# Inherited waits in place of stage barriers, and head pairs in one score product, in a hybrid attention, convolution and mixture-of-experts block

## What was changed

The four barriers are gone. A list records which buffer holds which stretch of the arena; when a stage lays a buffer over it, the buffer inherits the last write and the reads of whatever lay there, and so waits for those alone. In the second pass the first group makes v before q and k, and the zeroing of the q tile stands behind v. A score step has two matrix products of 256 columns (both heads of a pair, which share their keys) where it had four of 128. In the group of dilation 1, every second bank goes to the accumulator on ACT and not on DVE. In the merge the two gate products stand ahead of the two branch products.

```diff
+        space = []
+
+        def take(bufs, lo, hi):
+            old = [x for x in space if x[0] < hi and lo < x[1]]
+            for b in bufs:
+                inherit(b, [x[2] for x in old if x[2] is not b])
+            for x in old:
+                space.remove(x)
+                for a_, z_ in ((x[0], min(x[1], lo)), (max(x[0], hi), x[1])):
+                    if a_ < z_:
+                        space.append((a_, z_, x[2]))
+            for b in bufs:
+                space.append((lo, hi, b))
+
...
             else:
                 b_wqkv = b_wqkv_next
-                S.barrier(skip=b_xin + b_xn4)
-
-            if u > 0:
                 b_q = Buf("q")
-                for b in b_xin:
-                    b_q.r[id(b.sem)] = (b.sem, b.cnt)
-                zero_q(b_q)
+            take([b_ab], 172 * KB, 184 * KB)
             S.dma("sp", lambda e: e.dma_start(out=ab_sb, in_=abias_d.rearrange("p (a b) -> p a b", a=6)), writes=[b_ab], sembuf=b_ab)
             acc_od = view(128 * KB, [128, 4, U], F32)
-            b_acc_od = Buf("acc_od")
+            b_acc_od, b_acc_odh = Buf("acc_od"), Buf("acc_odh")
             NSL = 4
             pTs = [view(A3 + i * KB, [128, 512], BF16) for i in range(NSL)]
             Ssb = [view(A3 + 4 * KB + i * 2 * KB, [128, 512], F32) for i in range(NSL)]
...
             b_wcv = [Buf("wcv%d" % i) for i in range(2)]
+            take([b_k], 92 * KB, 108 * KB)
+            take([b_v], 108 * KB, 124 * KB)
+            for i in range(NSL):
+                take([b_pT[i]], (160 + i) * KB, (161 + i) * KB)
+                take([b_Ssb[i]], (164 + 2 * i) * KB, (166 + 2 * i) * KB)
             if u > 0:
-                for b in b_xin + b_xn4:
-                    for d in (b_k, b_wcv[0]):
-                        d.r[id(b.sem)] = (b.sem, b.cnt)
+                take([b_acc_od, b_acc_odh], 128 * KB, 160 * KB)
+                for i in range(2):
+                    take([b_wcv[i]], (184 + 6 * i) * KB, (190 + 6 * i) * KB)
...
+                def do_q():
+                    for c in range(2):
+                        for tb in range(4):
+                            if u > 0 or g > 0:
+                                q_block(bw, c, tb, pbn[0] % 4)
+                                pbn[0] += 1
...
+                def do_k():
+                    precast(1)
...
+                def do_v():
+                    precast(1)
...
+                if u > 0 and g == 0:
+                    do_v()
+                    take([b_q], 64 * KB, 80 * KB)
+                    zero_q(b_q)
+                    do_q()
+                    do_k()
+                else:
+                    do_q()
+                    do_k()
+                    do_v()
...
-                    for h in range(4):
-                        fns.append(lambda e, h=h, bk=bk, ks=ks, qs=qs: e.matmul(
-                            banks[bk][:, h * 128:(h + 1) * 128], lhsT=k_sb[:, h // 2, sl_(ks, dil)],
-                            rhs=q_sb[:, h // 2, h % 2, sl_(qs, dil)], start=True, stop=True))
+                    for c in range(2):
+                        fns.append(lambda e, c=c, bk=bk, ks=ks, qs=qs: e.matmul(
+                            banks[bk][:, c * 256:(c + 1) * 256].rearrange("p (a n) -> p a n", a=2), lhsT=k_sb[:, c, sl_(ks, dil)],
+                            rhs=q_sb[:, c, :, sl_(qs, dil)], start=True, stop=True))
                     S.op("pe", fns, reads=[b_k, b_q], writes=[pb[bk]])
...
-                        if g == 0:
+                        if g == 0 and j % 2 == 1:
+                            S.op("act", lambda e: e.copy(out=dst, in_=src), reads=[pb[nb]], writes=[b_acc_odh])
+                        elif g == 0:
                             S.op("dve", lambda e: e.tensor_copy(out=dst, in_=src), reads=[pb[nb]], writes=[b_acc_od])
                         else:
-                            S.op("dve", lambda e: e.tensor_tensor(out=dst, in0=dst, in1=src, op=ALU.add), reads=[pb[nb]], writes=[b_acc_od])
+                            S.op("dve", lambda e: e.tensor_tensor(out=dst, in0=dst, in1=src, op=ALU.add), reads=[pb[nb], b_acc_odh], writes=[b_acc_od])
 
...
                     emit_rest(i)
                     if i % 8 == 7:
                         precast(1)
-            S.barrier()
 
             attn_T = view(A3, [128, 2, U], BF16)
             ybT = view(A1, [128, 6, U], BF16)
             b_attn, b_yb = Buf("attn_T"), Buf("ybT")
+
+            take([b_attn], 160 * KB, 168 * KB)
+            take([b_yb], 64 * KB, 88 * KB)
...
+            for i in range(2):
+                take([b_c1[i]], (88 + 2 * i) * KB, (90 + 2 * i) * KB)
+                take([b_u[i]], 92 * KB + i * 8256, 92 * KB + (i + 1) * 8256)
+            take([b_cg[0]], 108 * KB + 512, 110 * KB + 512)
+            take([b_cg[1]], 182 * KB, 184 * KB)
+            take([b_cge], 110 * KB + 512, 110 * KB + 528)
+            take([b_wout], 111 * KB, 127 * KB)
+            for i in range(2):
+                take(b_bun[i], bo[i], bo[i] + 6 * KB)
...
             conv_out(*its[-1], len(its) - 1)
-            S.barrier()
 
             mrg = view(128 * KB, [128, 8, U], BF16)
+            b_mrg = [Buf("mrg%d" % i) for i in range(4)]
+            take(b_mrg, 128 * KB, 160 * KB)
...
+            take(b_bun[2], bo[2], bo[2] + 6 * KB)
+            take([b_sq], 191 * KB, 193 * KB)
+            for i in range(4):
+                take([b_gt[i]], (88 + 2 * i) * KB, (90 + 2 * i) * KB)
...
                     if it4 in (26, 28, 30):
                         k = (it4 - 26) // 2
-                        if u + 1 < NU:
-                            for ev in [b_xt[k].w] + list(b_xt[k].r.values()):
-                                b_xin[k].r[id(ev[0])] = ev
+                        take([b_xin[k]], (96 + 4 * k) * KB, (100 + 4 * k) * KB)
                         load_xin(k)
                     it4 += 1
+                    S.op("pe", [lambda e, dc=dc: e.matmul(banks[bG0][:, :], lhsT=wg_b[sl][:, 0, dc, :], rhs=hT[:, dc, oblk],
+                                                          start=(dc == 0), stop=(dc == 7)) for dc in range(8)],
+                         reads=[b_bun[sl][0], b_hT[ob0 // 512]], writes=[pb[bG0]])
+                    S.op("pe", [lambda e, dc=dc: e.matmul(banks[bG1][:, :], lhsT=wg_b[sl][:, 1, dc, :], rhs=hT[:, dc, oblk],
+                                                          start=(dc == 0), stop=(dc == 7)) for dc in range(8)],
+                         reads=[b_bun[sl][0], b_hT[ob0 // 512]], writes=[pb[bG1]])
                     S.op("pe", [lambda e, h=h: e.matmul(banks[bYA][:, :], lhsT=wao_b[sl][:, h, :], rhs=attn_T[:, h, blk],
                                                         start=(h == 0), stop=(h == 1)) for h in range(2)],
                          reads=[b_bun[sl][1], b_attn], writes=[pb[bYA]])
                     S.op("pe", [lambda e, c=c: e.matmul(banks[bYB][:, :], lhsT=wco_b[sl][:, c, :], rhs=ybT[:, c, blk],
                                                         start=(c == 0), stop=(c == 5)) for c in range(6)],
                          reads=[b_bun[sl][2], b_yb], writes=[pb[bYB]])
-                    S.op("pe", [lambda e, dc=dc: e.matmul(banks[bG0][:, :], lhsT=wg_b[sl][:, 0, dc, :], rhs=hT[:, dc, oblk],
-                                                          start=(dc == 0), stop=(dc == 7)) for dc in range(8)],
-                         reads=[b_bun[sl][0], b_hT[ob0 // 512]], writes=[pb[bG0]])
-                    S.op("pe", [lambda e, dc=dc: e.matmul(banks[bG1][:, :], lhsT=wg_b[sl][:, 1, dc, :], rhs=hT[:, dc, oblk],
-                                                          start=(dc == 0), stop=(dc == 7)) for dc in range(8)],
-                         reads=[b_bun[sl][0], b_hT[ob0 // 512]], writes=[pb[bG1]])
...
-            S.barrier()
...
+
+            for i in range(3):
+                take([b_h2T[i]], (160 + 2 * i) * KB, (162 + 2 * i) * KB)
+            take([b_sq], 191 * KB, 193 * KB)
+            for i, o in enumerate((184, 186, 188, 193, 195)):
+                take([b_xn4[i]], o * KB, (o + 2) * KB)
+            for i, o in enumerate((64, 68, 72, 76)):
+                take([b_xin[3 + i]], o * KB, (o + 4) * KB)
+            if u + 1 < NU:
+                for i in range(4):
+                    take([b_xt[i]], (166 + 4 * i) * KB, (170 + 4 * i) * KB)
+            else:
+                take([b_r], 80 * KB, 96 * KB)
+                take([b_r], 166 * KB, 180 * KB)
 
             def p4_wout(ot):
                 for half in range(2):
@@ -962,6 +1034,8 @@
                         p1.trans(ot // 2)
                     if ot == 6:
                         b_wqkv = b_wqkv_next = [Buf("wqkv_%d" % j) for j in range(3)]
+                        for j in range(3):
+                            take([b_wqkv[j]], (80 + 4 * j) * KB, (84 + 4 * j) * KB)
                         load_qkv(0)
             assert len(early) <= 28, len(early)
             p4_router(NT_OWN - 1)
```

(69 more changed lines are left out.)

## The program it belongs to

```python
h = rmsnorm(x, g_mix)                                  # (4, 8192, 1024)
proj = h @ w_in
q, k, v, bg, cg, xin, gate_logits = split(proj)
# attention: 3 groups of 4 heads (64 wide), dilations 1, 4, 16;
# a query sees 64 keys on each side, in steps of the dilation, with ALiBi
for g in range(3):
    o[g], s[g] = dilated_window_attention(q[:, :, g], k[:, :, g], v[:, :, g], window[g], dilation[g])
y_a = (sum_g of o[g] weighted by its softmax denominator) @ w_attn_out
y_b = (bg * conv3(cg * xin)) @ w_conv_out              # depthwise, 768 channels
gates = sigmoid(gate_logits + b_gate)
x = x + (gates[0] * y_a + gates[1] * y_b) @ w_out
h2 = rmsnorm(x, g_ffn)
x = x + top-2 experts (of 8, in the best of 4 groups) of SwiGLU(h2)   # 32 experts, width 512
out = rmsnorm(x, g_final)
```

## The kernel as it stood

| | before |
|---|---|
| median of the runs | 2364.26 us |
| profiled execution | 2352.03 us |
| its span, slowest core | 2350.5 us |
| busy PE / DVE / ACT / POOL | 1914.4 / 1162.8 / 702.8 / 395.6 us |
| chain that ended last, by engine | PE 73%, DMA 12%, DVE 6%, issue 5%, ACT 2% |

### Profiler output for the unedited kernel

One profiled execution on the slowest core, in us unless ns is written; L12 is line 12 of the kernel. 1 busy time (PEld: TensorE's weight loads), 2 busy tenths in 40 slices (PEclk: granted clock), 3 DMA queues, 4 the chain that ended last, 5 costly groups with the idle time before them and its releaser, 6 DMA issues.

```text
span 2350.5 us, 40143 instructions; the slowest of 8 cores (2329.3 to 2350.5 us)
## 1 busy us (share of the span) xinstructions
PE 1914.4 (81%) x11833; PEld 1002.5 (43%) x11833; DVE 1162.8 (49%) x1575; ACT 702.8 (30%) x1131; POOL 395.6 (17%) x668
## 2 busy tenths in 40 slices
PE   5789999989998889999989996299899999992000
PEld 2546564434444546564444443144444444441000
DVE  5566255654445366255644347534334334343555
ACT  5444232123336254233112233222222222221111
POOL 3200000011102100000000001233333333331111
PEclk8899968999999999968999998599999999996555
DMA  8899748673239699738562135399999978976998
GB/s 239 172 118 119 98 66 122 110 129 76 54 107 286 124 120 121 102 62 135 105 124 33 22 129 204 87 262 269 273 251 263 275 219 225 244 201 195 330 333 312
DMA packets 89806, 394.67 MB, mean 168 GB/s; under 512 B 19320, under 2 KB 23672, under 8 KB 68608
## 3 DMA queue, kind: packets, MB, share of 16 engines
q0 software_dynamic: 48848, 186.81, 46.4%
q1 hardware_dynamic: 40752, 205.29, 26.0%
HBM read 725.31 MB, written 158.86 MB: 376 GB/s over the span
## 4 chain that ended last, share of the span: by engine, by line
PE 73%; DMA 12%; DVE 6%; issue 5%; ACT 2%; SPq 1%; POOL 0%; DVEq 0%; POOLq 0%; ACTq 0%
PE bank L170 52%; PE bank L161 21%; DMA arena<-z_rows 7%; DVE arena L170 6%; ACT arena L170 2%; DMA arena<-x 2%; DMA arena<-xn_rows,arena 2%; DMA x_rows<-arena 1%; DMA arena<-w_conv_in 1%; SPq L170 1%; DMA arena<-w_qkv 0%; DVEq L152 0%; POOL arena L170 0%; DMA z_rows<-arena 0%; POOL stat_c L170 0%
## 5 line engine op out<-in xcount | busy, mean ns | idle before, releaser
L170 PE MATMUL bank<-arena 128*128 128x512 bf16 (+4 forms) x7128 | 1272.9, 340 | 104.9 <-DVE arena L170 67.5
L170 PEld LDWEIGHTS bank<-arena 128*128 128x128 bf16 (+1 forms) x7128 | 648.1, 109 | 710.4 <-issue 219.1
L170 DVE TENSOR_TENSOR arena<-arena,bank 128x512 f32<-128x512 f32 (+2 forms) x407 | 290.4, 718 | 622.1 <-PE bank L161 321.9
L161 PE MATMUL bank<-arena 128*128 x2280 | 541.3, 381 | 27.5 <-issue 21.6
L161 PEld LDWEIGHTS bank<-arena 128*128 128x128 bf16 x2280 | 215.2, 98 | 270.2 <-issue 75.6
L170 ACT COPY arena<-bank 128x512 f32<-128x512 f32 (+2 forms) x251 | 141.0, 562 | 427.3 <-PE bank L161 209.1
L170 ACT ACTIVATE arena<-arena 128x1024 bf16<-128x1024 f32 (+3 forms) x162 | 143.6, 905 | 323.6 <-DVE arena L170 294.1
L170 DVE TENSOR_TENSOR arena<-bank,arena 128x512 f32<-128x512 f32 x258 | 172.0, 688 | 96.2 <-PE bank L170 53.7
L170 PE MATMUL bank<-ident_bf,arena 128*128 128x128 bf16 x1780 | 152.3, 228 | 65.8 <-ACT arena L170 40.6
L170 DVE CAST arena<-bank 128x512 bf16<-128x512 f32 (+4 forms) x122 | 82.1, 673 | 250.2 <-PE bank L170 173.4
L170 PEld LDWEIGHTS bank<-ident_bf,arena 128*128 128x128 bf16 x1780 | 126.4, 102 | 127.1 <-issue 75.1
(11 more groups left out here) (50 smaller groups left out, 694.2 us busy)
## 6 DMA issues: line engine op xcount, KB each, us to landing
arena<-w_bf SPq DMA_DIRECT2D x95, 2048.0 KB
arena<-w_experts POOLq DMA_DIRECT2D x95, 1024.0 KB
w_bf<-w_experts POOLq DMA_DIRECT2D x64, 1024.0 KB, 13.6
arena<-x SPq DMA_DIRECT2D x80, 512.0 KB, 8.0
arena<-z_rows SPq DMA_DIRECT2D x32, 1024.0 KB, 20.1
x_rows<-arena SPq DMA_DIRECT2D x32, 512.0 KB, 4.8
arena<-x_rows SPq DMA_DIRECT2D x32, 512.0 KB, 17.1
out<-arena SPq DMA_DIRECT2D x32, 512.0 KB, 15.9
```

The source lines that it names most:

```text
L161: ins = getattr(e, name)(*a, **{x: (v.fn() if x in late else v) for x, v in k.items()})
L170: ins = getattr(e, name)(*a, **k)
```

## Expected

The prediction took PE to bound the two passes, with gains where it is idle or slow. Products 22, group 1 6 and barriers 23 us sum to 51 us, so 2364 becomes 2313 us, range 2290 to 2345.

## Timing with the edit

Change in run time: -0.87%.

The changed kernel takes 2347.34 us (median of 7 runs, 2335.11 at the lowest), the kernel before 2361.59 us (median of 7, 2356.39 at the lowest). The ratio of their undisturbed runs is 0.9913, with a 95% interval of 0.9889 to 0.9936: 20 us, or 0.9%, less, and 26 to 15 us by the interval. Forecast were 51 us and a time of 2313 us. Three of the seven runs of the changed kernel (one die at a granted clock of 0.83 to 0.85 and not 0.90) and two of the seven before took 91 to 113 us longer than the fastest; the ratio leaves them out, and the others have medians of 2339.87 and 2360.85 us. The median of all seven lies 2 us above the stated range of 2290 to 2345 us.

The account below looks back on a forecast made before the run.

Parts of the forecast that it names:

- Paired products: Group 3's steps, PE-bound: two score products fewer fall from 1.65 to 1.3 us a step, 11 us a pass, 22 us in all.
- the price of one more product: Group 3's score products: of 0.28 us each, about 0.17 us is what one more product with strided weights costs.
- Group 1's share for ACT: Group 1's DVE-bound steps: 8 of 48 DVE instructions go to ACT, 3 us a pass counted, 6 us in all.
- The waits in a pass: PE's idle time before convolution and merge, 8 us a pass gained, and before the output stage, 1 us of 3.3.
- what the prediction feared: End of the pass: transfers that start earlier run into loads; part of the case ending at about 2366 us.
- The start of pass 2: Pass boundary: of 2.4 us idle at the q tile and some 4 us of barrier waits, 5 us gained.
- The experts: The expert stage after the two passes: its 900 us stay as they are.
- The strongest way to the other side: Groups 1 and 2: idler PE drops to clock 0.50, steps go from 1.0 to 1.3 us, 4 x 10 us lost.

## Looking back

### Why the prediction named the right side and more than twice the gain

**The main cause of what was measured.** The kernel got 20 us faster because PE no longer stands still between the stages of a pass: from the last exp of group 3 to the output stage's first router product it is 25.5 us faster in the two passes together. (Here and below, what a stage gained is the difference of the two traces, as the mean of the eight cores.) PE's wait before the convolution, 3.0 to 3.1 us on every core, is gone; that before the merge fell from 6.0 or 6.1 us to 1.5 or 1.6 us; that before the output stage, 2.8 to 3.3 us, is gone. That makes some 10.6 us in each pass, and the low clock behind the waits comes on top (below).

Between the two kernels these places differ in the barrier, the waits that stand in for it, and in the merge the gates' products ahead of the branches'. No run changes one of them alone, but the traces let the merge's 4.5 us be divided. The last convolution output on DVE is what the branch products need. First the kernel before, core 1, from the chain of work that ended last (start, us, what; "issue" is time for which the profile shows no wait), then PE and DVE of the changed kernel in the same place:

```profile
502.11 0.70 DVE arena L170
502.80 0.91 issue
503.71 8.26 PE bank L170 x24
```

```profile
487.71 7.93 PE L170 MATMUL bank<-arena 128*128 128x512 bf16 x36
...
496.21 0.69 DVE L170 TENSOR_TENSOR arena<-arena,bank 128x512 bf16<-128x512 f32 x1 [0.17 <-DVE arena L170]
...
497.15 3.18 PE L170 MATMUL bank<-arena 128*128 128x512 bf16 x14 [1.51 <-DVE arena L170]
```

The output is ready at 502.80 and at 496.90. PE went on 0.9 us after it where the barrier stood, and goes on 0.25 us after it now: 0.65 us are the lighter wait's. The other 3.9 us are 18 products of 0.216 us (16 of the gates, 2 of the attention branch, among the 36 of the row) that now run while DVE finishes. With the inherited waits and the old order only the 2 of the attention branch could have run there, and PE would still have waited some 5 us (an estimate: 1.51 + 16 x 0.216). So the barrier's end alone is worth about 1 us at the merge and 3 us at each of the two other places; the 3.5 us of the gates need both the new order and the barrier gone. Whether PE's clock would have fallen behind a wait of 5 us, no run shows.

**Paired products: forecast 22 us, measured 1.4 us. This step failed, and it is the shortfall.** The prediction subtracted from the 0.28 us of a product with 128 columns the time of 128 columns at 1.2 GHz, and called the remaining 0.17 us the price of one more product. That remainder isn't a price of the product; it belongs to the columns. (The 0.28 us, busy time over count, was itself too high: the products start 0.24 us apart.) PE's timeline at the start of each group's steps shows it, core 1, first the kernel before (16 products of 128 columns in groups 1 and 2; the row of group 3 holds 16 and four small ones):

```profile
119.52 1.05 PE L170 MATMUL bank<-arena 128*128 128x128 bf16 x16 [0.75 <-DVE arena L170]
...
202.28 2.05 PE L170 MATMUL bank<-arena 128*128 128x128 bf16 x16 [1.01 <-DVE arena L170]
...
311.46 4.35 PE L170 MATMUL bank<-arena 128*128 128x128 bf16 x20 [1.01 <-DVE arena L170]
```

and the changed one (8 products of 256 columns, and in group 3's row four small ones besides):

```profile
120.80 1.03 PE L170 MATMUL bank<-arena 128*128 128x256 bf16 x8 [0.74 <-DVE arena L170]
...
198.10 2.00 PE L170 MATMUL bank<-arena 128*128 128x256 bf16 x8 [1.01 <-DVE arena L170]
...
306.92 4.27 PE L170 MATMUL bank<-arena 128*128 128x256 bf16 x12 [1.01 <-DVE arena L170]
```

Half the products for the same 2048 columns take the same time in every group: 1.05 and 1.03 us, 2.05 and 2.00, 4.35 and 4.27. What changes the time is the step between the queries and keys, 1, 4 and 16 elements in the three groups: 1.0, 2.0 and 4.3 us. By the starts of neighbouring products a column costs 0.44 ns in group 1 (56 ns for 128), 0.92 in group 2 (118 ns) and 1.9 in group 3 (242 ns), and for 256 columns it is 0.47, 0.84 and 1.9 ns. So the steps of group 3, from the first exp to the last, took 48.6 us after 49.3 in each pass.

Nor is it the clock that makes them slow. These are the first microseconds of group 3's steps in the changed kernel, core 1:

```profile
core 1: us, PE busy (x) PEld busy (x) DVE busy (x) ACT busy (x) POOL busy (x), PEclk, DMA share, GB/s
306.90:309.00 2.10, 2.08 (x5) 0.79 (x6) 0.69 (x1) 0.03 (x1) 0.00 (x0) 1.00 0.00 0
309.00:311.00 2.00, 2.00 (x10) 0.56 (x8) 1.45 (x3) 1.57 (x3) 0.00 (x0) 0.79 0.00 0
311.00:313.00 2.00, 2.00 (x15) 0.60 (x12) 0.93 (x2) 1.29 (x2) 0.00 (x0) 0.50 0.00 0
```

At a granted clock of 1.00 (2.4 GHz) the first products already start 0.45 to 0.47 us apart, and later at 0.50 (1.2 GHz) 0.485 us. The clock falls after the slow products have begun; it doesn't make them slow. The prediction took 1.2 GHz as the pace of the columns, and both ran together in the stretch it looked at. Group 1 and group 2, both at 1.00 and with 56 and 118 ns for the same 128 columns, would have told them apart in the trace before the change.

Of the two sides the moving one is the likelier cause, by two comparisons. First, the change halved the loads of weights in group 3, and they kept their step of 16 elements, but the time went with the columns: 242 ns for one load and 128 columns, 485 ns for one load and 256. Second, the v products of group 3 load weights 16 elements apart too, and stream 256 columns that lie side by side; in the kernel before, core 1:

```profile
300.00:305.00 5.00, 5.00 (x48) 5.00 (x47) 1.38 (x2) 0.59 (x1) 0.00 (x0) 1.00 1.00 129
```

These products start 0.109 us apart, 0.43 ns a column, and so do the v products of groups 1 and 2, whose weights lie 1 and 4 elements apart; weights with that step cost no time that shows. A kernel that changes one side of the score products alone wasn't measured. The Trainium skill ("Advanced Engine Details and Errata", SBUF Cachelines) says that the SBUF has lines of 16 bytes, and that at least two accesses to a line are needed for full speed. The trace agrees for group 3, where each bf16 column lies 32 bytes from the next. It doesn't for group 2: steps of 8 bytes put two columns in a line, and a column still costs 0.84 to 0.92 ns where 0.44 to 0.47 is the full pace.

**Group 1's share for ACT: forecast 6 us, measured 4.4 us** (3.1 and 1.3). Right: DVE bounded those steps, and eight of its 48 instructions went away. Group 2's steps, which got the paired products and not this, changed by 0.2 us.

**The waits in a pass: forecast 18 us, measured 25.5 us.** Right in kind, and too low in size. It counted 8 us a pass for the waits before the convolution and the merge, where the traces show 7.6, and 1 us for the output stage, and it missed two things. The output product was held to need the last merged tile, and 1 us of 3.3 was counted. But it waits by quarters of the tokens, and the first quarter is merged three iterations before the end: PE runs on without a wait, which is 3.1 us a pass. And an idle PE loses more than the idle time. The kernel before, core 1, around the barrier ahead of the merge:

```profile
core 1: us, PE busy (x) PEld busy (x) DVE busy (x) ACT busy (x) POOL busy (x), PEclk, DMA share, GB/s
497.70:503.70 6.00, 0.00 (x0) 0.02 (x1) 4.50 (x7) 0.00 (x0) 0.53 (x1) 0.92 0.61 94
503.70:506.00 2.30, 2.29 (x6) 0.85 (x7) 0.00 (x0) 0.00 (x0) 1.59 (x3) 0.50 1.04 132
506.00:508.00 2.00, 2.00 (x6) 0.66 (x5) 0.00 (x0) 0.00 (x0) 0.00 (x0) 0.50 0.87 137
508.00:511.00 3.00, 3.00 (x12) 1.18 (x11) 0.00 (x0) 0.00 (x0) 0.00 (x0) 0.73 0.98 239
```

and the changed kernel in the same place:

```profile
497.10:500.00 2.90, 2.85 (x14) 1.34 (x15) 1.51 (x3) 1.62 (x2) 0.00 (x0) 1.00 1.00 136
```

After 6 us without a product the clock is 0.50 for over 4 us, 12 products in 4.3 us. With a wait of 1.5 us it stays at 1.00, 14 products in 2.9 us. Over all cores, the first 24 products behind the merge's barrier took 6.5 to 8.1 us and those behind the output stage's 5.2 to 8.4 us, where 24 take 5.18 us at full pace, as they do behind the shorter wait on every core of the changed kernel: 6.3 us in the two passes together on the mean core. So the terms are 21.2 us of waits and 6.3 us of low clock, less 2.9 us that the convolution gave back (next); that is 24.6 of the 25.5 us.

**Given back in the convolution.** The loads of w_conv_in share a queue with conversions of expert weights of 1 MB each, and PE now comes to them earlier. PE's waits in the attention, convolution and merge of both passes, core 1, before:

```profile
PE bank L170 <- DMA arena<-w_conv_in: 0.5, 1, 0.5
```

and after:

```profile
PE bank L170 <- DMA arena<-w_conv_in: 5.9, 4, 2.3
```

On seven of the eight cores the wait grew, by 0.7 to 5.4 us; on the eighth it shows in neither, and the mean is 2.9 us. The loads land after 14.8 us in the median before and 16.2 us after, 19.3 and 22.8 us at the most (core 1). The one behind the longest wait, 2.31 us, was issued 8.4 us earlier than before, at 383.45 in place of 391.85, and took 22.76 us to land. The convolution came nearer to the pace of its own loads. The 25.5 us above are what is left after this loss. This is a part of what the prediction feared, that transfers which start earlier run into other loads.

**The start of pass 2: forecast 5 us faster, measured 3.2 us slower. This step failed too.** The prediction counted some 4 us of PE's waits at the barrier and 2.4 us at the q tile, and took 5 of them as gained. The trace of the kernel before doesn't have them: PE waited 1.5 to 2.1 us at that barrier, and at the q tile 2.40 us on core 1 alone, 0 to 1.04 us on the seven others; 2.5 us together on the mean core. And the waits didn't go. In the changed kernel they are 4.3 us on every core, 3.31 us at the q tile and 0.97 us before the first score product: k now stands last in the stage, and the scores need its last bank, where v stood last before. The timeline of the changed kernel, core 1, all engines:

```profile
770.38 0.42 DVE L170 CAST arena<-bank 128x256 bf16<-128x256 f32 x1 [1.93 <-PE bank L170]
771.72 3.47 DVE L170 MEMSET arena<- 64x4096 bf16 x1 [0.91 <-issue]
775.31 3.50 POOL L170 MEMSET arena<- 64x4096 bf16 x1 [12.57 <-DVE arena L170]
778.90 0.58 ACT L170 CAST arena<-bank 64x512 bf16<-64x512 f32 x1 [8.83 <-POOL arena L170]
```

The zeroing is written behind v in the program, so DVE comes to it only after the last v bank (770.38), and POOL's half waits for DVE's, since both write one buffer. The first q bank is taken away at 778.90, and PE, which had filled four banks ahead, waits 3.31 us. v, which was to cover the zeroing, covers none of it: the zeroing only moved from the start of the stage into its middle. Besides, v now runs in the first microseconds after the thinly filled end of the output stage:

```profile
751.90:758.00 6.10, 6.10 (x38) 4.34 (x34) 1.50 (x3) 0.00 (x0) 0.61 (x1) 0.56 0.87 206
758.00:764.00 6.00, 6.00 (x59) 5.17 (x57) 0.69 (x1) 1.17 (x2) 0.52 (x1) 1.00 1.05 156
```

At a clock of 0.56 it gets 38 products done in the time of 59. Before, that time of low clock fell on q products that ran ahead of the wait for the zeroing anyway. The waits make 1.8 of the 3.2 us; the low clock on v, some 2 us by the two rows (an estimate), covers the rest.

**The experts: forecast unchanged, measured 6.8 us longer.** At the last router product of pass 2 the mean core is 28.0 us ahead, at its end 21.2 us; 2.4 us go before the first expert product and 4.4 us in the expert products, which run from 7 us shorter to 11 us longer by core. Two stretches with the same distance from their start, core 1, before and after:

```profile
1565.00:1665.00 100.00, 89.86 (x527) 44.64 (x526) 36.64 (x44) 24.37 (x45) 33.62 (x45) 0.97 1.00 268
```

```profile
1536.00:1636.00 100.00, 85.56 (x503) 42.49 (x503) 35.47 (x42) 23.12 (x42) 31.95 (x42) 0.96 1.00 259
```

The DMA engines are full in both, move 3% less, and PE does 24 products fewer. PE's wait for gathered rows (xn_rows) grew from 4.2 to 6.3 us in the mean of the cores. The spread also grew, from 21 us (2329.3 to 2350.5) to 41 us (2297.3 to 2338.3), so that the slowest core of the profiled executions gained only 12 us where the mean core gained 21. The profiled execution of the changed kernel is like its others: in its four undisturbed runs the mean core took 2318.5 to 2321.7 us and the spread was 34 to 41 us. That of the kernel before, at 2352.03 us, is 4 us faster than the fastest of that kernel's seven runs, so it may be a fast draw, and part of the 6.8 us may be its luck. Whether the memory served the cores more unevenly because they came to it earlier stays open.

The strongest way to the other side in the prediction, that fewer products would let the clock fall in groups 1 and 2, didn't come: in group 2 of pass 1 it is 0.96 where it was 1.00 (core 1), and the steps there took 0.2 us less.

Sum of what was forecast and what came: products 22 and 1.4 us, group 1 6 and 4.4, waits in the passes 18 and 25.5, start of pass 2 5 and -3.2; that is 51 and 28. The experts then gave 7 us back. That the time came as near the stated range as 2 us is in part luck: the waits brought 7.5 us more than was counted, and made up for a part of the 20.6 us that the products didn't bring.

### What to carry to other kernels

Before a fixed price per instruction is read off a mean, look for the same instruction with another access pattern in the same trace: here the same score product cost 56, 118 and 242 ns in three groups, and joining two of them saved 1.4 us in the whole kernel. Where PE waits for DVE at the end of a stage, taking a barrier away gives little (here 0.65 us) unless PE has work that doesn't need DVE's last result: here the gates' products, worth 3.5 us a pass. Where PE waits for several microseconds between stages, count the low clock behind the wait as well as the wait. And work that is to be hidden behind another stage must stand ahead of that stage in the program of its own engine, not behind it.

### What was not expected of the hardware

- Matmuls whose operands step by 4 and 16 bf16 elements along the partition take 2.1 and 4.3 times as long as with a step of 1, at a granted clock of 1.00 (128 columns: 56, 118 and 239 ns from start to start), and with 16 the time is nearly the same at a granted clock of 1.00 and of 0.50 (0.45 to 0.47 us and 0.485 us for 256 columns).
- Weights that step by 16 elements showed no cost beside 256 moving columns that lie side by side (0.109 us a product, as with steps of 1 and 4).
- After 6 us without a product PE's clock stood at 0.50 for over 4 us of full work; after 1.5 us it stayed at 1.00.
